# The end of each neighbourhood-attention unit joined to the start of the next, in a Hymba-style encoder block

## Chip, cores and metric

The kernel runs on one core of a Trainium2 chip. The metric is the device time of the whole program in microseconds, lower is better; all matrices are float32, and where the code says f32r a value is split into a high and a low part that TensorE multiplies in its one-pass format.

## What is computed

One layer of an encoder over two groups of tokens (1024 and 512, width 1024, each with 16 meta tokens). Its first half is one combined projection and two kinds of attention heads; the second half, a mixture of 16 experts, takes most of the time and is not touched.

```python
h = _rmsnorm(x, norm_mix)
proj = h @ w_in                                   # q, k, v of both kinds of heads
na_q, na_k, na_v, d_q, d_k, d_v = jnp.split(proj, splits, axis=-1)
# neighbourhood attention: 8 heads of 64; each query sees 8 x 16 neighbours on a grid and 16 meta tokens
s_loc = jnp.einsum('bqhd,bkqjhd->bhqkj', qr, kr) * scale + bias
s_met = jnp.einsum('bqhd,bmhd->bhqm', qr, km) * scale + meta_bias
p = jax.nn.softmax(jnp.concatenate([s_loc, s_met], axis=-1), axis=-1)
out = einsum(p_loc, vr) + einsum(p_met, vm)
# differential attention with rotary positions, then
x = x + jnp.concatenate([na_out, diff_out], axis=-1) @ w_out
x = x + _expert_choice_ffn(_rmsnorm(x, norm_ffn), ...)
```

## The kernel before

The heads are worked off in pairs. Four units (u = 0 to 3) do two neighbourhood heads each, then four units do the differential heads. While unit u attends, the projection of the next unit (uu = u + 1, up to the first differential unit, uu = 4) is computed between its steps: 12 chunks (NCH) of 384 or 416 columns, each in two halves of 12 matmuls (`project(uu, n, half, bank, banks)`, L1665), alternating between PSUM banks 6 and 7.

A neighbourhood unit has 13 steps (NS): 12 blocks of 128 queries with windows of 256 or 384 keys, and step 12, the 32 meta rows. A step n passes through five operations on four engines:

- `scores(n)` on TensorE (L1716, L1720; for the meta step L1708), into banks 0 and 1;
- on VectorE the sum with the bias and the row's extreme (L1244), and on ScalarE the exponentials (L890), both heads one after the other;
- `transposed(n)` on TensorE (L1739, L1740; meta step L1731): the weights turned, into banks 4 and 5 (window keys of head 0 and head 1) and 3 (meta keys);
- copies of the turned weights to SBUF: head 0 by ScalarE (L882), head 1 and the meta columns by VectorE (L1231, L1232);
- `weighted(n)` on TensorE (first L1753, meta values, then L1760) into bank 2, and on VectorE `na_mix_part` (L1182), which divides by the sums; SyncE stores the result (L698).

Everything is written out by hand: each engine has its own program, the order within it is the order in the code, and semaphores tie them. TensorE's loop runs over s = 1 to 13: `scores(s)`, first half of chunk s, `transposed(s-1)`, second half of chunk s, `weighted(s-1)`. There are chunks only up to s = 11. `scores(0)` and both halves of chunk 0 stand before the loop, after a wait for all 12 evacuated chunks of this unit's projection.

ScalarE's loop (L865) runs over s = 0 to 13: evacuate chunk s-1 (`evac`, L811; for the last chunk of K seven copies), split weights, copy the turned weights of step s-1, exponentials of step s. VectorE's (L1216) runs over s = 0 to 14: `evac_v`, the mix of step s-2, copies of step s-1, bias of step s, then weight splits and, in unit 3, `rotate`, which applies the rotary positions to the first differential unit's projection. Before each unit's loop VectorE waits for the last `weighted` of the unit before and makes `v_meta` (L1215).

SyncE issues all loads and stores in one order (L675 on): at s = 4, 8, 12 a slice of projection weights (`load_w`; the third waits for chunk 11), at s = 7, 10, 13 value windows for the next unit, at s = 3, 9, 13 a bias table in 13 transfers (`load_bias`), each step's store, and in unit 3 the half swaps for the rotation (`swap_halves`, L639), each of which waits for the rotation of the one before.

Of the kernel before, what the change touches and what calls it, by code (L numbers as in the profile page):

```python
# [26 lines left out]
ALU = mybir.AluOpType  # L27
ACT = mybir.ActivationFunctionType
AX = mybir.AxisListType

P = 128
D = 1024
KD = D // P
N_META = 16
GRID_W = 64
DH = 64
# [3 lines left out]
FULL = N_REAL // P  # L40
TAIL = 2 * N_META
# [5 lines left out]
UNITS = 4  # L47
# [30 lines left out]
KCOLS = tuple(n * WIN for n in KROWS)  # L78
SLOT = sum(KCOLS) + 3 * N_META
# [4 lines left out]
SLOT_DMAS = 2 * 5 + 3  # L84
CREDIT = 1
# [57 lines left out]
def build(nc, x_all, w_in, w_out, w_router, w_gate, w_up, w_down, rpb, meta_bias, lambdas, vecs,  # L143
# [12 lines left out]
    with ctx:  # L156
# [253 lines left out]
        def apart(eng):  # L410

            eng.sem_inc(passed[eng.engine], 1)
# [15 lines left out]
        def na_store(u, n):  # L428
            return NT * u + n
# [42 lines left out]
        def exps(a, w):  # L472

            mid = KCOLS[0] + N_META
            return (slice(mid - N_META - w, mid), slice(mid, mid + N_META + w))[a]
# [303 lines left out]
        def _(act):  # L779
# [11 lines left out]
            def squares(t):  # L791
                b, rows = t % 2, x_rows(t)
                if t >= 2:
                    act.wait_ge(rstd_ready, t - 1 + CREDIT)
                act.wait_ge(x_in[b], 16 * (t // 2) + 16)
                act.activation(junk[0:rows, b, :], xt[0:rows, b, :], ACT.Square,
                               scale=D ** -0.5, accum_out=ms[0:rows, b, :]).then_inc(ss_ready, 1)
# [13 lines left out]
            def evac(uu, n, bank):  # L811
# [21 lines left out]
                else:  # L833
# [10 lines left out]
                        ins = copy(qTs[uu % 2][:, N_REAL:NTOK], ps[:, off + N_REAL - c0:off + NTOK - c0], DH ** -0.5)  # L844
                    ins.then_inc(pj_evac, 1)

            squares(0)
            squares(1)
            for j in range(3):
# [14 lines left out]
            for u in range(UNITS):  # L864
                for s in range(NS + 1):  # L865
                    if 0 <= s - 1 < NCH:
                        evac(u + 1, s - 1, 6 + (s - 1) % 2)
                    if u == 0 and s in (1, 4):
                        split_wq(1, 1 + s // 4)
                    if s in (6, 10):  # L870
                        split_wq(u + 2, s // 4 - 1)
                    if u > 0 and s == 2:
                        split_wq(u + 1, 2)
                    if s >= 1:
                        n = s - 1
                        ct, kind, block = NA[n]
                        act.wait_ge(na_t, u * NS + n + 1)
                        if n >= 1:
                            act.wait_ge(na_o, u * NS + n)
                        if kind is not None:  # L880
                            w = KCOLS[kind]
                            copy(et_na[:, 0, 0:w], ps[:, 4 * BANK:4 * BANK + w]).then_inc(na_et_a, 1)  # L882
                    if s < NS:
                        ct, kind, block = NA[s]
                        rows, w = (TAIL, 0) if kind is None else (P, KCOLS[kind])
                        for a in range(2):
                            act.wait_ge(na_sb, 2 * (u * NS + s) + a + 1 + CREDIT)
                            if s >= 4:
                                act.wait_ge(na_mix, u * NS + s - 3 + CREDIT)
                            act.activation(e_na[0:rows, exps(a, w)], e_na[0:rows, exps(a, w)], ACT.Exp,  # L890
                                           bias=nmax[0:rows, a, 0:1], scale=-1.0,
                                           accum_out=ssum[0:rows, s % 4, a:a + 1]).then_inc(na_e, 1)

            def split_wo(k):

# [191 lines left out]
        def _(dve):  # L1087
# [91 lines left out]
                own.settle(dve)  # L1179
                dve.tensor_tensor(dst[:, c0:c1], dst[:, c0:c1], swp[:, 0:c1 - c0], ALU.add).then_inc(qk_rot, 1)  # L1180

            def na_mix_part(u, n):  # L1182
                rows = TAIL if NA[n][1] is None else P
                dve.wait_ge(na_e, 2 * (u * NS + n) + 2)
                own.mark(dve.reciprocal(rec[0:rows, n % 4, :], ssum[0:rows, n % 4, :]))
                dve.wait_ge(na_o, u * NS + n + 1)
                own.settle(dve)
                g = na_store(u, n)
                if g >= MIXR:
                    dve.wait_ge(mix_out[g % MIXR], 16 * (g // MIXR))  # L1190
                dve.tensor_tensor(mix[0:rows, g % MIXR, :].rearrange("p (a d) -> p a d", a=2),
                                  ps[0:rows, 2 * BANK:2 * BANK + P].rearrange("p (a d) -> p a d", a=2),
                                  rec[0:rows, n % 4, :].rearrange("p (a o) -> p a o", o=1).to_broadcast([rows, 2, DH]),
                                  ALU.mult).then_inc(na_mix, 1)

            for t in range(NT + 2):
                if t < NT:
# [11 lines left out]
            evac_v(0, 3)  # L1209
            split_wq(1, 0)  # L1210
            for u in range(UNITS):
                if u > 0:
                    dve.wait_ge(na_o, NS * u)
                dve.wait_ge(v_evac, 4 * (u + 1) + CREDIT)
                dve.tensor_tensor(v_meta[:, :], v0[0:TAIL, FULL, :], pmask[:, :], ALU.mult).then_inc(vm_ready, 1)  # L1215
                for s in range(NS + 2):  # L1216
                    n = s - 2 if u < UNITS - 1 else s - 10
                    if 0 <= n < 4:
                        evac_v(u + 1, n)
                    if 0 <= s - 2 < NS:  # L1220
                        na_mix_part(u, s - 2)
                    if 0 <= s - 1 < NS:
                        n = s - 1
                        ct, kind, block = NA[n]
                        rows = TAIL if kind is None else P
                        dve.wait_ge(na_t, u * NS + n + 1)
                        if n >= 1:
                            dve.wait_ge(na_o, u * NS + n)
                        if kind is not None:
                            w = KCOLS[kind]  # L1230
                            dve.tensor_copy(et_na[:, 1, 0:w], ps[:, 5 * BANK:5 * BANK + w])  # L1231
                        dve.tensor_copy(et_meta[:, 0:rows], ps[0:2 * N_META, 3 * BANK:3 * BANK + rows]).then_inc(na_et_d, 1)  # L1232
                    if s < NS:
                        ct, kind, block = NA[s]
                        i = 3 * u + (2 if kind is None else ct)
                        dve.wait_ge(bias_in[i % 2], 16 * SLOT_DMAS * (i // 2 + 1))
                        dve.wait_ge(na_s, u * NS + s + 1)
                        if s >= 1:
                            dve.wait_ge(na_e, 2 * (u * NS + s))
                        rows, w, k = (TAIL, 0, 0) if kind is None else (P, KCOLS[kind], kind)  # L1240
                        apart(dve)
                        for a in range(2):
                            c0 = a * SLOT + BOFF[k] + (KCOLS[0] if kind is None and a == 0 else 0)
                            dve.tensor_tensor_reduce(  # L1244
                                out=e_na[0:rows, exps(a, w)], in0=ps[0:rows, a * BANK:a * BANK + w + N_META],
                                in1=bias[0:rows, i % 2, c0:c0 + w + N_META],
                                scale=-1.0, scalar=3e38, op0=ALU.add, op1=ALU.min,
                                accum_out=nmax[0:rows, a, 0:1]).then_inc(na_sb, 1)
                    if u == 0 and s in (1, 4):
                        split_wq(1, 1 + s // 4)  # L1250
                    if s in (6, 10):
                        split_wq(u + 2, s // 4 - 1)
                    if u > 0 and s == 2:
                        split_wq(u + 1, 2)
                    if u == UNITS - 1 and 0 <= s - 2 < ROPES:
                        rotate(0, s - 2)
# [381 lines left out]
        def _(pe):  # L1638
# [57 lines left out]
                    v_rows(0, n // 3)  # L1696

            for u in range(UNITS):
                qT, kT = qTs[u % 2], kTs[u % 2]

                def scores(s):
                    ct, kind, block = NA[s]
                    pe.wait_ge(na_sb, 2 * (u * NS + s) + CREDIT)
                    if kind is None:
# [56 lines left out]
                                                v_na[:, vc, f], start=False, stop=(a == 1 and j == len(chunks) - 1))  # L1761
                    ins.then_inc(na_o, 1)

                pe.wait_ge(pj_evac, NCH * u + NCH)
                scores(0)
                for half in range(2):
                    project(u + 1, 0, half, 6, 2)
                v_at = 4 * order(u + 1).index(2) + 1
                for s in range(1, NS + 1):
                    if s < NS:  # L1770
                        scores(s)
                    if s < NCH:
                        project(u + 1, s, 0, 6 + s % 2, 2)
                    pe.wait_ge(v_evac, 4 * (u + 1) + min(max(s - v_at, 0), 4) + CREDIT)
                    transposed(s - 1)
                    if s < NCH:
                        project(u + 1, s, 1, 6 + s % 2, 2)
                    weighted(s - 1)
                    if 0 <= s - v_at < 4:
                        v_rows(u + 1, s - v_at)  # L1780
# [438 lines left out]
```

## Time and profile before

| | us |
|---|---|
| three runs | 3057.69, 3053.72, 3050.44; median 3053.72 |
| the profiled execution | 3051.2 |
| its span, first to last instruction | 3049.4 |
| neighbourhood units (from the profile) | about 95 to 503 |
| TensorE busy, of the span | 2911.2 |
| VectorE, ScalarE busy | 1924.7, 1514.5 |
| mean granted TensorE clock | 0.972 |

The profile page gives busy time by engine and by line; a timeline lists the instructions of one engine in order of start, with the idle time before one, and what ended it, in brackets. The end of a matmul is modelled, and matmuls overlap, so distances are best taken from start to start. The granted clock is 1.00 at 2.4 GHz and 0.50 at 1.2 GHz.

### The profile page before, as it was taken

Reading aid. Unit: us, or ns where it says so; the run is one execution under the profiler, and the core shown is the slowest. Engines: PE = TensorE matmul, PEld = TensorE weight load, DVE = VectorE, ACT = ScalarE, POOL = GpSimd, SP = SyncE. Lnnn points to the kernel's source line nnn. Section 1 sums busy time; section 2 is a strip of 40 time slices with the busy share of each in tenths; the row PEclk is TensorE's granted clock in tenths of the full one; section 3 lists DMA queues with packets and bytes.
Section 4 is the critical chain, followed back from the end, with each engine's and each line's share of the span. In section 5 each row is a group of like instructions: output and inputs, shape, how many; then the busy total and the mean of one; then the engine's idle time right before and its main releaser. Section 6 shows DMA issues by size and latency. Waiting matters only on the chain.

```text
span 3049.4 us, 49214 instructions
## 1 busy us (share of the span) xinstructions
PE 2911.2 (95%) x19059; PEld 2733.3 (90%) x19059; DVE 1924.7 (63%) x3139; ACT 1514.5 (50%) x2588; POOL 453.6 (15%) x361
## 2 busy tenths in 40 slices
PE   7999999999987995899999999999999999999997
PEld 6888988877765784899999999999999999999997
DVE  6222334666667337677677677677777777767775
ACT  4233322434335222456566566565665666656664
POOL 1000000000001000211321320330330231131134
PEclk9999999999999997899999999999999999999998
DMA  5322221111111343688888888888888888888887
GB/s 157 100 73 71 69 67 33 39 31 33 26 64 37 129 137 104 213 242 257 236 236 253 237 240 255 232 248 246 232 254 230 246 254 229 251 246 233 257 266 226
DMA packets 650796, 532.72 MB, mean 175 GB/s; under 512 B 32606, under 2 KB 633854, under 8 KB 650578
## 3 DMA queue, kind: packets, MB, share of 16 engines
q1 hardware_dynamic: 626114, 487.04, 54.2%
q0 software_dynamic: 24464, 42.65, 6.0%
q8 instruction: 152, 2.49, 0.3%
q14 instruction: 66, 0.54, 0.1%
HBM read 475.15 MB, written 42.74 MB: 170 GB/s over the span
## 4 chain that ended last, share of the span: by engine, by line
PE 76%; DVE 4%; DMA 1%; issue 1%; ACT 1%; POOL 1%; SPq 0%; DVEq 0%; ACTq 0%; POOLq 0%
PE ps L1993 40%; PE ps L1994 18%; PE ps L1665 5%; PE ps L1906 4%; PE ps L1835 3%; PE ps L1797 3%; PE ps L1814 1%; DVE e_df L1318 1%; PE ps L1932 1%; PE ps L1833 1%; DMA raw<-w_down_dram 1%; PE ps L1848 0%; PE ps L1894 0%; PE ps L1924 0%; ACT e_df L926 0%
## 5 line engine op out<-in xcount | busy, mean ns | idle before, releaser
L1993 PE MATMUL ps<-xe,w_hi 128*128 128x392 f32 x4096 | 1194.7, 364 | 18.2 <-DVE xe L1540 18.2
L1994 PE MATMUL ps<-xe,w_lo 128*128 128x196 f32 x4096 | 1034.5, 253 | 0.0
L1521 DVE TENSOR_TENSOR w_lo<-raw,w_hi 128x2048 fp32r<-128x2048 f32 x384 | 875.9, 2285 | 0.0
L1993 PEld LDWEIGHTS ps<-xe,w_hi 128*128 128x128 f32 x4096 | 770.1, 188 | 18.3 <-issue 18.3
L1994 PEld LDWEIGHTS ps<-xe,w_lo 128*128 128x128 f32 x4096 | 785.3, 192 | 0.0
L783 ACT ACTIVATE w_hi<-raw 128x2048 fp32r<-128x2048 f32 x384 | 732.4, 1911 | 40.1 <-DMA raw<-w_down_dram 37.2
L1993 PE MATMUL ps<-hid,w_hi 128*128 128x392 f32 x2048 | 600.6, 365 | 3.4 <-DVE hid L1526 3.4
L1994 PE MATMUL ps<-hid,w_lo 128*128 128x196 f32 x2048 | 518.0, 253 | 0.0
L2107 POOL DMA_INDIRECT residual_rows<-ye,idx_scatter x105 | 218.8, 2084 | 1190.8 <-ACT ye L783 1163.3
L1994 PEld LDWEIGHTS ps<-hid,w_lo 128*128 128x128 f32 x2048 | 393.7, 192 | 0.0
L1993 PEld LDWEIGHTS ps<-hid,w_hi 128*128 128x128 f32 x2048 | 386.1, 189 | 3.6 <-DVE hid L1526 3.6
L1557 DVE TENSOR_TENSOR gusum<-ps,part 128x392 f32<-128x392 f32 x256 | 145.1, 567 | 383.8 <-ACT part L783 383.1
L783 ACT ACTIVATE part<-ps 128x392 f32<-128x392 f32 x256 | 127.4, 498 | 452.0 <-PE ps L1994 452.0
L1665 PE MATMUL ps<-hT_hi,wq_hi 128*128 128x384 f32 (+1 forms) x768 | 284.4, 370 | 4.9 <-DVE hT_lo L1132 4.1
L1665 PE MATMUL ps<-hT_lo,wq_hi 128*128 128x384 f32 (+1 forms) x768 | 266.1, 347 | 0.0
L1665 PE MATMUL ps<-hT_hi,wq_lo 128*128 128x384 f32 (+1 forms) x768 | 265.5, 346 | 0.0
L926 ACT ACTIVATE e_df<-e_df,nmax 128x1040 f32<-128x1040 f32 (+3 forms) x112 | 112.3, 1003 | 140.4 <-DVE e_df L1318 140.4
L1665 PEld LDWEIGHTS ps<-hT_hi,wq_hi 128*128 128x128 f32 x768 | 148.3, 193 | 15.3 <-issue 6.2
L1665 PEld LDWEIGHTS ps<-hT_lo,wq_hi 128*128 128x128 f32 x768 | 148.7, 194 | 0.3
L1665 PEld LDWEIGHTS ps<-hT_hi,wq_lo 128*128 128x128 f32 x768 | 147.8, 192 | 0.4
L2095 POOL DMA_INDIRECT xg<-normed_rows,idx_gather x112 | 140.9, 1258 | 42.7 <-issue 29.3
L2046 POOL TENSOR_TENSOR rstd_d<-ms_d,half_neg 128x4 f32<-128x4 f32 (+2 forms) x3 | 9.3, 3118 | 914.0 <-DVE ms_d L1267 914.0
(195 smaller groups left out, 3233.4 us busy)
## 6 DMA issues: line engine op xcount, KB each, us to landing
raw<-w_gate_dram SPq DMA_DIRECT2D x128, 1024.0 KB, 6.0
raw<-w_up_dram SPq DMA_DIRECT2D x128, 1024.0 KB, 5.8
raw<-w_down_dram SPq DMA_DIRECT2D x128, 1024.0 KB, 5.9
wqkv<-w_in_dram SPq DMA_DIRECT2D x24, 512.0 KB, 4.1
xt<-x_all_dram SPq DMA_DIRECT2D x12, 512.0 KB, 4.6
v_na<-v SPq DMA_DIRECT2D x64, 96.0 KB, 2.3
mixed_heads<-mix SPq DMA_DIRECT2D x96, 64.0 KB
mixs<-mixed_heads SPq DMA_DIRECT2D x12, 512.0 KB, 3.8
```

Source lines behind the costliest of these rows:

```text
L783: return act.activation(out, in_, ACT.Copy, scale=scale)
L926: act.activation(e_df[0:rows, s % 2, c, 0:w], e_df[0:rows, s % 2, c, 0:w], ACT.Exp, bias=nmax[0:rows, s % 2, c:c + 1], scale=-1.0, accum_o ...
L1521: dve.tensor_tensor(w_lo[:, n % NW, :], raw[:, n % NRAW, :], w_hi[:, n % NW, :].bitcast(f32), ALU.subtract).then_inc(lo_done, 1)
L1557: dve.tensor_tensor(gusum[:, m % 2, :, :], src[:, :, 0:SLOTS], part[:, m % 2, :, :], ALU.add).then_inc(sum_done, 1)
L1665: ins = pe.matmul(ps[:, off:off + c1 - c0], wt[:, p, k, :], x[:, k, c0:c1], start=(k == 0 and j == 0), stop=(k == KD - 1 and j == 2))
L1797: ins = pe.matmul(ps[0:rows, o + j * 512:o + (j + 1) * 512], q, kT[f, (k0 + 4 * j) * P:(k0 + 4 * j + 4) * P], start=True, stop=True)
L1835: ins = pe.matmul(o, et_df[:, b, j * P:j * P + rows], v[:, k0 + j, :], start=False, stop=(j == kt - 1))
L1906: ins = pe.matmul(ps[0:rows, off:off + 512], x[:, b, k, 0:rows], w[:, k, n * 512:(n + 1) * 512], start=(k == 0 and j == 0), stop=(k == KD ...
L1993: pe.matmul(out, w_hi[:, slot, cols], x.rearrange("p h n -> p (h n)"), start=first, stop=False)
L1994: return pe.matmul(out[:, 0:SLOTS], w_lo[:, slot, cols], x[:, 0, :], start=False, stop=last)
L2095: pool.indirect_dma_start(out=xg[:, t, :], out_offset=None, in_=h_quarters, in_offset=bass.IndirectOffsetOnAxis(ap=idx_gather[:, t:t + 1], ...
L2107: pool.indirect_dma_start(out=acc_quarters, out_offset=bass.IndirectOffsetOnAxis(ap=idx_scatter[:, t:t + 1], axis=0), in_=ye[:, t, :], in_ ...
```

## The change

The four neighbourhood units become one sequence of 52 steps, g = 13u + s, on TensorE, ScalarE and VectorE.

- TensorE: in units 0 to 2, where s = 13, the next unit's `scores(0)` runs ahead of `transposed(12)`, the first half of the chunk 0 of the projection after next between the two, and its second half between `transposed(12)` and `weighted(12)`. The stretch before the loop remains for unit 0 alone. In every unit the second half of chunk 11 moves from step 11 (between `transposed(10)` and `weighted(10)`) to step 12 (between the meta step's scores and `transposed(11)`).
- ScalarE: the exponentials of the next unit's step 0 are issued at the end of s = 13.
- VectorE: the two tail rounds of units 0 to 2 are gone; the mix of step 11 and the copies of step 12 go to the next unit's round 0, the mix of step 12 to its round 1, where `v_meta` is now made too.
- SyncE's program stays as it is, and so do all transfers and all arithmetic.

TensorE's part of the diff, whole, and the core of the others:

```diff
-                pe.wait_ge(pj_evac, NCH * u + NCH)
-                scores(0)
-                for half in range(2):
-                    project(u + 1, 0, half, 6, 2)
+                if u == 0:
+                    pe.wait_ge(pj_evac, NCH)
+                    scores(0, 0)
+                    for half in range(2):
+                        project(1, 0, half, 6, 2)
                 v_at = 4 * order(u + 1).index(2) + 1
                 for s in range(1, NS + 1):
+                    ahead = s == NS and u < UNITS - 1
                     if s < NS:
-                        scores(s)
+                        scores(u, s)
+                    elif ahead:
+                        pe.wait_ge(pj_evac, NCH * (u + 2))
+                        scores(u + 1, 0)
                     if s < NCH:
                         project(u + 1, s, 0, 6 + s % 2, 2)
+                    elif s == NCH:
+                        project(u + 1, NCH - 1, 1, 6 + (NCH - 1) % 2, 2)
+                    elif ahead:
+                        project(u + 2, 0, 0, 6, 2)
                     pe.wait_ge(v_evac, 4 * (u + 1) + min(max(s - v_at, 0), 4) + CREDIT)
                     transposed(s - 1)
-                    if s < NCH:
+                    if s < NCH - 1:
                         project(u + 1, s, 1, 6 + s % 2, 2)
+                    elif ahead:
+                        project(u + 2, 0, 1, 6, 2)
                     weighted(s - 1)
```

```diff
+                    g = u * NS + s
+                    if s < NS or u < UNITS - 1:
+                        if s < NS and (s > 0 or u == 0):
+                            na_exps(g)
+                        elif s == NS:
+                            na_exps(g)
...
-                if u > 0:
-                    dve.wait_ge(na_o, NS * u)
-                dve.wait_ge(v_evac, 4 * (u + 1) + CREDIT)
-                dve.tensor_tensor(v_meta[:, :], v0[0:TAIL, FULL, :], pmask[:, :], ALU.mult).then_inc(vm_ready, 1)
-                for s in range(NS + 2):
+                tail = 2 if u == UNITS - 1 else 0
+                for s in range(NS + tail):
...
+                    g = u * NS + s
+                    if g >= 2:
+                        na_mix_part(g - 2)
+                    if s == (1 if u > 0 else 0):
+                        if u > 0:
+                            dve.wait_ge(na_o, NS * u)
+                        dve.wait_ge(v_evac, 4 * (u + 1) + CREDIT)
+                        dve.tensor_tensor(v_meta[:, :], v0[0:TAIL, FULL, :], pmask[:, :], ALU.mult).then_inc(vm_ready, 1)
+                    if 1 <= g <= NS * UNITS:
+                        na_turned(g - 1)
                     if s < NS:
+                        na_biased(g)
```

## Rows read from the trace of the kernel before

**Rows 1.** The page, part 1: busy time, share of the span, instructions.

```profile
PE 2911.2 (95%) x19059; PEld 2733.3 (90%) x19059; DVE 1924.7 (63%) x3139; ACT 1514.5 (50%) x2588; POOL 453.6 (15%) x361
```

**Rows 2.** TensorE's waits, 95 to 505 us: total, times, longest.

```profile
PE ps L1753 <- DVE et_meta L1232: 8.3, 9, 2.9
```

**Rows 3.** TensorE's timeline, end of unit 0: start, duration, line, operation [idle before].

```profile
185.31 0.43 PE L1665 MATMUL ps<-hT_hi,wq_hi 128*128 128x416 f32 x1
...
187.75 0.48 PE L1753 MATMUL ps<-v_meta,et_meta 32*128 32x128 f32 x2
...
189.65 0.24 PE L1708 MATMUL ps<-kT,qT 64*32 64x16 f32 x4
189.82 0.66 PE L1739 MATMUL ps<-ident,e_na 128*128 128x128 f32 x4
...
191.48 0.45 PE L1753 MATMUL ps<-v_meta,et_meta 32*128 32x128 f32 x2 [0.90 <-DVE et_meta L1232]
...
194.45 0.60 PE L1753 MATMUL ps<-v_meta,et_meta 32*32 32x128 f32 x2 [0.46 <-DVE et_meta L1232]
194.98 1.65 PE L1716 MATMUL ps<-kT,qT 64*128 64x384 f32 x4
...
202.05 0.92 PE L1716 MATMUL ps<-kT,qT 64*128 64x384 f32 x4
...
203.03 0.44 PE L1665 MATMUL ps<-hT_hi,wq_hi 128*128 128x384 f32 x1
...
205.24 0.82 PE L1739 MATMUL ps<-ident,e_na 128*128 128x128 f32 x6
```

**Rows 4.** Stretches: length, busy of PE, PEld, DVE, ACT, POOL; clock; DMA share, GB/s.

```profile
96.25:99.75 3.50, 3.50 (x13) 3.50 (x12) 0.41 (x2) 1.28 (x4) 0.00 (x0) 0.51 0.61 136
191.75:198.75 7.00, 6.54 (x27) 5.18 (x26) 2.00 (x9) 1.28 (x6) 0.00 (x0) 0.51 0.29 66
...
556.00:631.00 75.00, 71.75 (x466) 58.37 (x466) 55.98 (x121) 32.94 (x73) 0.00 (x0) 1.00 0.13 35
```

**Rows 5.** VectorE's timeline, the meta copies of steps 10 and 11 of unit 0.

```profile
186.06 0.27 DVE L1232 COPY et_meta<-ps 32x128 f32<-32x128 f32 x1
...
190.96 0.27 DVE L1232 COPY et_meta<-ps 32x128 f32<-32x128 f32 x1
```

**Rows 6.** ScalarE's timeline, the evacuation of chunk 11 in unit 0.

```profile
187.86 0.90 ACT L783 ACTIVATE kT<-ps 128x64 f32<-128x64 f32 x7
```

**Rows 7.** TensorE's timeline, the end of unit 1, then of unit 3.

```profile
290.19 0.24 PE L1708 MATMUL ps<-kT,qT 64*32 64x16 f32 x4
...
292.02 0.46 PE L1753 MATMUL ps<-v_meta,et_meta 32*128 32x128 f32 x2 [0.90 <-DVE et_meta L1232]
...
293.44 0.20 PE L1731 MATMUL ps<-ident,e_na 32*32 32x32 f32 x1
...
302.90 0.59 PE L1716 MATMUL ps<-kT,qT 64*128 64x384 f32 x2
...
497.60 0.66 PE L1739 MATMUL ps<-ident,e_na 128*128 128x128 f32 x4 [0.48 <-DVE v L1150]
...
502.12 0.18 PE L1731 MATMUL ps<-ident,e_na 32*32 32x32 f32 x1 [0.93 <-DVE v L1152]
```

**Rows 8.** First swaps of unit 3: SyncE's issues, their landing, VectorE's first use.

```profile
408.99 13.11 SPq L650 DMA_DIRECT2D swp<-qT  x8
...
swp<-qT SPq DMA_DIRECT2D x4, 48.0 KB, 5.4
...
418.02 0.54 DVE L1177 TENSOR_TENSOR qT<-qT,cos 128x384 f32<-128x384 f32 x1
```

**Rows 9.** TensorE's timeline, other waits: unit 0's start, and the differential attention.

```profile
93.70 0.92 PE L1716 MATMUL ps<-kT,qT 64*128 64x384 f32 x4 [0.99 <-ACT kT L783]
...
95.54 0.46 PE L1665 MATMUL ps<-hT_hi,wq_hi 128*128 128x384 f32 x1 [0.79 <-DVE wq_lo L1139]
...
625.56 0.48 PE L1833 MATMUL ps<-v,et_df 16*128 16x128 f32 x2 [1.23 <-ACT et_df L783]
```

More of the change, by code:

```diff
@@ L845, in evac, with na_exps @@
                     ins.then_inc(pj_evac, 1)
+            def na_exps(g):
+                ct, kind, block = NA[g % NS]
+                rows, w = (TAIL, 0) if kind is None else (P, KCOLS[kind])
+                for a in range(2):
+                    act.wait_ge(na_sb, 2 * g + a + 1 + CREDIT)
+                    if g >= 4:
+                        act.wait_ge(na_mix, g - 3 + CREDIT)
+                    act.activation(e_na[0:rows, exps(a, w)], e_na[0:rows, exps(a, w)], ACT.Exp,
+                                   bias=nmax[0:rows, a, 0:1], scale=-1.0,
+                                   accum_out=ssum[0:rows, g % 4, a:a + 1]).then_inc(na_e, 1)
             squares(0)
@@ L874, in _ @@
                     if s >= 1:
[L875 to L879, printed above, removed]
+                        g = u * NS + s - 1
+                        ct, kind, block = NA[s - 1]
+                        act.wait_ge(na_t, g + 1)
+                        if g >= 1:
+                            act.wait_ge(na_o, g)
                         if kind is not None:
@@ L882, in _ @@
                             copy(et_na[:, 0, 0:w], ps[:, 4 * BANK:4 * BANK + w]).then_inc(na_et_a, 1)
[L883 to L892, printed above, removed]
+                    g = u * NS + s
[4 more added lines that the diff above has]
+                            na_exps(g)
             def split_wo(k):
@@ L1180, in rotate, with na_mix_part @@
                 dve.tensor_tensor(dst[:, c0:c1], dst[:, c0:c1], swp[:, 0:c1 - c0], ALU.add).then_inc(qk_rot, 1)
[L1182 to L1186, printed above, removed]
+            def na_mix_part(g):
+                rows = TAIL if NA[g % NS][1] is None else P
+                dve.wait_ge(na_e, 2 * g + 2)
+                own.mark(dve.reciprocal(rec[0:rows, g % 4, :], ssum[0:rows, g % 4, :]))
+                dve.wait_ge(na_o, g + 1)
                 own.settle(dve)
-                g = na_store(u, n)
                 if g >= MIXR:
@@ L1192, in na_mix_part, with na_turned, na_biased @@
                                   ps[0:rows, 2 * BANK:2 * BANK + P].rearrange("p (a d) -> p a d", a=2),
-                                  rec[0:rows, n % 4, :].rearrange("p (a o) -> p a o", o=1).to_broadcast([rows, 2, DH]),
+                                  rec[0:rows, g % 4, :].rearrange("p (a o) -> p a o", o=1).to_broadcast([rows, 2, DH]),
                                   ALU.mult).then_inc(na_mix, 1)
+            def na_turned(g):
+                ct, kind, block = NA[g % NS]
+                rows = TAIL if kind is None else P
+                dve.wait_ge(na_t, g + 1)
+                if g >= 1:
+                    dve.wait_ge(na_o, g)
+                if kind is not None:
+                    w = KCOLS[kind]
+                    dve.tensor_copy(et_na[:, 1, 0:w], ps[:, 5 * BANK:5 * BANK + w])
+                dve.tensor_copy(et_meta[:, 0:rows], ps[0:2 * N_META, 3 * BANK:3 * BANK + rows]).then_inc(na_et_d, 1)
+            def na_biased(g):
+                u, (ct, kind, block) = g // NS, NA[g % NS]
+                i = 3 * u + (2 if kind is None else ct)
+                dve.wait_ge(bias_in[i % 2], 16 * SLOT_DMAS * (i // 2 + 1))
+                dve.wait_ge(na_s, g + 1)
+                if g >= 1:
+                    dve.wait_ge(na_e, 2 * g)
+                rows, w, k = (TAIL, 0, 0) if kind is None else (P, KCOLS[kind], kind)
+                apart(dve)
+                for a in range(2):
+                    c0 = a * SLOT + BOFF[k] + (KCOLS[0] if kind is None and a == 0 else 0)
+                    dve.tensor_tensor_reduce(
+                        out=e_na[0:rows, exps(a, w)], in0=ps[0:rows, a * BANK:a * BANK + w + N_META],
+                        in1=bias[0:rows, i % 2, c0:c0 + w + N_META],
+                        scale=-1.0, scalar=3e38, op0=ALU.add, op1=ALU.min,
+                        accum_out=nmax[0:rows, a, 0:1]).then_inc(na_sb, 1)
             for t in range(NT + 2):
@@ L1219, in _ @@
                         evac_v(u + 1, n)
[L1220 to L1232, printed above, removed]
@@ L1233, in _ @@
-                    if s < NS:
[L1234 to L1248, printed above, removed]
+                    g = u * NS + s
@@ L1698, in _, with scores @@
             for u in range(UNITS):
-                qT, kT = qTs[u % 2], kTs[u % 2]
-                def scores(s):
+                def scores(u, s):
+                    qT, kT = qTs[u % 2], kTs[u % 2]
                     ct, kind, block = NA[s]
```

## The prediction, made before the changed kernel ran

> **What bounds the kernel now.** I read the page first, then the list of TensorE's waits, then the timelines of TensorE, VectorE and ScalarE at the end of each unit, then the granted clock in stretches, and last SyncE's issues. On the page TensorE is busy for 95% of the span [rows 1]. The stretch that the change touches runs from about 95 to 503 us (four units of 13 steps, 0 to 12), and there TensorE waits almost nowhere: in all 52 steps the largest entry is 8.3 us, in 9 places, before the first matmul of `weighted` (L1753), which waits for VectorE's copy of the turned meta columns [rows 2]. Inside a unit TensorE runs without a gap, so only what the unit ends lose can be won.
>
> A unit end in the timeline of unit 0 [rows 3]: until 185.31 TensorE turns the weights of step 10, then runs the second half of projection chunk 11 (12 matmuls, to 187.75), then `weighted(10)`, and from 189.65 the scores of step 12 (the meta rows). No projection is left for steps 11 and 12. So `transposed(11)` at 189.82 is followed by 0.90 us of waiting and `transposed(12)` by 0.46 us. The next unit's `scores(0)` and both halves of its chunk 0 follow at 194.98, and `scores(1)` starts at 202.05. The second loss is the clock: from 191.75 to 198.75 it is granted at 0.51 of full speed, the level of 1.2 GHz [rows 4]. So a unit end costs about 1.4 us of waiting and about 3 us of matmuls at half speed. There are four such ends; the first three lead to another unit, the fourth to the differential attention.
>
> **The change part by part.** No arithmetic is added or removed. All cost is in the order, so I lay the same instructions in the new order for unit 0, at the clock of 2.4 GHz, each with its duration from the timeline.
>
> Step 11 loses its second half of chunk 11: after `transposed(10)` TensorE has nothing until VectorE has copied. VectorE's meta copy of step 10 starts at 186.06 and takes 0.27, so it ends at 186.33 [rows 5]; in step 11 of before, the copy that starts at 190.96 ends at 191.23 and the matmul follows at 191.48 [rows 3, 5], 0.25 later. So `weighted(10)` can start at 186.58, 1.27 after 185.31. Before, 2.44 us of projection hid all of that. This is a **new wait**: about 1.0 us idle once the turning has drained.
> `weighted(10)` takes 189.65-187.75 = 1.90, meta scores 0.17 (189.82-189.65), the moved half 2.44 [rows 3].
> `transposed(11)` and the wait behind it: 191.48-189.82 = 1.66, unchanged, because the half now stands ahead of the turning, not behind it [rows 3]. ScalarE's evacuation of chunk 11 (7 copies, 0.90 us [rows 6]) is now queued in front of its copy of the turned weights: it starts when the half is done, ends some 1.0 us later, and the copy then ends 1.4 us after the turning began, as VectorE's does (191.23-189.82). I take nothing for it; at most its 0.90 shows.
> `weighted(11)` at full clock: 293.44-292.02 = 1.42 [rows 7].
> `scores(0)` of the next unit 203.03-202.05 = 0.98; a half of chunk 0 205.24-203.03 = 2.21; `transposed(12)` 0.20 [rows 3, 7]; the other half 2.21; `weighted(12)` about 0.3 (0.53 at half clock, 194.98-194.45 [rows 3]).
> Sum: 1.27+1.90+0.17+2.44+1.66+1.42+0.98+2.21+0.20+2.21+0.30 = 14.76, so `scores(1)` starts at 200.07 instead of 202.05: **1.98 us won**. Unit 1 takes 302.90-290.19 = 12.71 from its meta scores to the next `scores(1)` [rows 7], unit 0 202.05-189.65 = 12.40, so unit 1 wins 0.31 more, 2.29. Unit 2's end repeats unit 0's. Together 6.2 us.
> Unit 3 has no unit behind it. It gets the new wait and the moved half but not the overlap: `weighted(10)` comes 1.17 earlier (2.44-1.27), the half adds 2.44, and it hides the 0.48 us that `transposed(11)` waits for a V copy there [rows 7]; 2.44-1.17-0.48 = **0.8 us lost**. The waits of 0.90 and 0.93 us behind it stay. Net with no fall of the clock: -6.2+0.8 = -5.4 us.
>
> What the moved work meets. VectorE at the boundary does the mix of step 11, the meta copy, then both biased scores of the new step: about 0.2+2x0.5 us after `transposed(12)`, under the 2.2 us half behind which `scores(1)` stands. ScalarE's two exponentials follow and are wanted over 3 us later. `v_meta` goes one step later and is wanted two projection halves after that. Cost nothing; without that cover each would show with its own length, at most 1.3 us.
> SyncE's program is unchanged, but three things in it move. The load of the third weight slice waits for chunk 11, now some 3 us later; its use is two steps off. The window loads and the 13 bias loads start with the end of `weighted(11)`, at about the same time as before (194.2 against 193.8), while their users come 2 us earlier. In unit 3 the first half-swap for the rotation is queued behind them: issued from 408.99, landing 5.4 us after its issues (the last of the four at about 411), thus near 416.3, and VectorE wants it at 418.02 [rows 8]. With 2 us taken off, it wants it at 416.0, so that slack is used up, but the next thing TensorE needs from VectorE comes 3 us later. Cost 0, bound 2.0 (the whole gain of that boundary).
>
> **The clock** is the cost that the timeline of before doesn't show. New: a wait of about 1.0 us after step 10's turning, with only small matmuls (`weighted`) behind it, and as before 0.9 us after step 11's. Bounds: in 556 to 631 us TensorE has waits of up to 1.23 us between long matmuls and turnings and the clock stays at 1.00; at 93.70 and 95.54 it has two, of 0.99 and 0.79 us, and the clock is at 0.51 from 96.25 for 3.50 us, after which dense matmuls bring it back [rows 4, 9]. At unit ends it stays low for 7.00 us [rows 4], since light work and waits go on. The new unit end is nearer to the start of the unit at 95 us: dense projection follows each wait within 3 us. So a fall there should cost half of 3.5, 1.7 us, and it should not come every time. With one to two falls in the seven places (four first waits, three second) I take +2.5 us; bounds 0 and four falls, 6.8.
> The Trainium skill (TensorE: Matmul & The Clock Gate, "HAM oscillation — how this bites in real kernels") says that only long idle gaps bring the clock back to half rate, and none here is as long as it asks; by that rule the new waits would cost no clock and the sum would stay at -5.4. The trace speaks against it: the clock falls after gaps of 0.90 and 0.46 us [rows 3, 4].
>
> Sum: -5.4+2.5 = -2.9 us on the profiled execution's 3051.2 (span 3049.4 and 1.8 around it), 3048.3. That execution is 2.5 us under the median of the three runs, 3053.7, whose spread is 7 us; on the median's scale 3050.8.
>
> **The rivals.**
> A. No fall of the clock at the new waits: -5.4, time 3048.3 on the median's scale. For it: 75 us of differential attention with such waits at 1.00 [rows 4, 9]. Against it: the fall at 96.25.
> B. The new waits keep what was meant to go (slower). In step 11 of every unit TensorE waits 1.0 us, the clock falls there, and it stays low through the moved half, the turning and the second wait, as the 7.00 us of before, 3.4 us lost each time, in four places: -5.4+4x3.4 = +8.2, time 3061.9. It decides as soon as a fall costs over 1.4 us in each of the four. For it: every unit end of before falls. Against: the moved half is 2.4 us of dense matmul right behind the wait, which before stood ahead of it.
> C. Short falls of 1.7 us in all four first waits: -5.4+6.8 = +1.4, 3055.1, no change.
> D. The third boundary's gain is eaten by SyncE's late swap: the forecast +2.0, 3052.8.
> E. It does less than it says: the overlap holds only at the weight slices, if bias or window loads stop `scores(1)`. Their slack is two steps of 8 us; I give it nothing apart.
>
> **How the numbers follow.** Forecast (one or two short falls) 0.45, A 0.22, B 0.08, C 0.15, D 0.10. About 0.2% (6 us) is what a measurement of this kernel can tell from no change. All but B lie within it by the sums; A is at its edge, and my terms can be 1 to 2 us off, so I give 0.20 to faster by over 0.2%, 0.72 to within, 0.08 to slower. The range takes A less 2 us for the runs' spread, and C plus 3: 3046 to 3058.
>
> **What would show each step.** Right: in the changed profile TensorE waits about 1.0 us before L1753's counterpart in step 10's `weighted`, still 0.9 in step 11's, and 0 in the meta step of units 0 to 2; from meta scores to the next `scores(1)` 11.6 us where unit 0 had 12.4, with `weighted(10)` 1.2 earlier behind its turning; low-clock stretches at the unit ends 3.5 us long and not at all four. Wrong: low stretches of 7 us at step 11 (B), a `scores(1)` that waits for VectorE or for loads (E), a longer wait in unit 3 than the 2.9 us of before [rows 2] (D), or a wait in step 11 much longer than 0.9, by ScalarE's queue.

## The result, and the profile after

| | before | changed |
|---|---|---|
| median of the first comparison (10 runs each) | 3051.11 us | 3043.78 us |
| profiled execution, its span | 3051.2, 3049.4 us | 3042.1, 3040.1 us |
| mean granted TensorE clock | 0.972 | 0.977 |

The ratio is 0.9974, with a 95% interval of 0.9965 to 0.9982: 0.26% faster. Three further comparisons of the same two kernels gave 0.9990, 0.9974 and 0.9980 (below); the mean of the four is 0.998, 6.3 us. The forecast was 2.9 us less, 3050.8, with 3046 as the lower end; the measured 3043.8 lies below it.

The page of the changed kernel, part 1, against [rows 1]:

```profile
PE 2900.0 (95%) x19059; PEld 2722.5 (90%) x19059; DVE 1924.6 (63%) x3139; ACT 1514.0 (50%) x2588; POOL 455.8 (15%) x361
```

The same 19059 matmuls keep TensorE busy for 11 us less: they run at a higher clock. And it does not wait less. Its waits of 95 to 505 us, the view of [rows 2]:

```profile
PE ps L1766 <- DVE et_meta L1211: 5.5, 6, 1.0
PE ps L1766 <- ACT et_na L783: 5.1, 4, 2.4
PE ps L1766 <- issue: 1.1, 1, 1.1
```

L1766 is L1753 of before. Ahead of `weighted` it waited 8.3 us in all, now 11.7 (5.5+5.1+1.1). The 1.1 isn't the change's: it lies at 107.60, before any unit end, and a second trace of before has 0.7 us at the same place. At the unit ends alone TensorE waited 6.9 us and now waits 9.1. The end of unit 0 in TensorE's timeline, against [rows 3]:

```profile
186.48 0.45 PE L1766 MATMUL ps<-v_meta,et_meta 32*128 32x128 f32 x2 [1.04 <-DVE et_meta L1211]
...
188.35 0.24 PE L1721 MATMUL ps<-kT,qT 64*32 64x16 f32 x4
...
190.90 0.60 PE L1752 MATMUL ps<-ident,e_na 128*128 128x128 f32 x4
...
192.51 0.46 PE L1766 MATMUL ps<-v_meta,et_meta 32*128 32x128 f32 x2 [0.90 <-ACT et_na L783]
...
193.93 0.92 PE L1729 MATMUL ps<-kT,qT 64*128 64x384 f32 x4
...
199.67 0.40 PE L1766 MATMUL ps<-v_meta,et_meta 32*32 32x128 f32 x2
200.00 0.92 PE L1729 MATMUL ps<-kT,qT 64*128 64x384 f32 x4
```

The new wait between `transposed(10)` and `weighted(10)` is there (1.04), the one between `transposed(11)` and `weighted(11)` is unchanged (0.90, now ended by ScalarE's copy, which stands behind the evacuation), and that of the meta step is gone. I call them the first and the second wait of a unit end. From the meta scores to the next unit's second scores it takes 11.65 us, forecast 11.6, where before took 12.40.

From here on I take one measure for a unit end: the time from the start of the scores of step 11 to the start of the next unit's scores of step 1, and for unit 3 to the first scores of the differential attention. The ends of units 0, 1 and 3 in the kernel before (first fence) and of units 0, 1 and 3 in the changed one (second), columns as in [rows 4]:

```profile
181.48:202.05 20.57, 19.21 (x108) 16.68 (x107) 4.99 (x25) 4.92 (x21) 0.00 (x0) 0.83 0.26 69
282.02:302.90 20.88, 19.49 (x108) 17.09 (x108) 4.99 (x25) 4.92 (x21) 0.00 (x0) 0.84 0.26 67
...
488.37:503.26 14.89, 12.15 (x83) 10.20 (x82) 5.37 (x24) 3.69 (x12) 0.00 (x0) 0.97 0.16 45
```

```profile
181.38:200.00 18.62, 16.68 (x108) 14.52 (x107) 4.60 (x23) 4.99 (x22) 0.00 (x0) 1.00 0.24 64
279.98:298.60 18.62, 16.68 (x109) 14.52 (x108) 4.60 (x23) 5.00 (x22) 0.00 (x0) 1.00 0.25 63
...
481.94:498.73 16.79, 13.50 (x84) 11.64 (x83) 5.37 (x24) 3.69 (x12) 0.00 (x0) 0.90 0.14 39
```

The gain is 1.95 us at unit 0's end (20.57-18.62), 2.26 at unit 1's (20.88-18.62), 1.95 at unit 2's. Unit 3's end loses 1.90 (16.79-14.89). So the four unit ends hold 4.3 us of the 9.3 by which the two spans differ.

At unit 0's end TensorE is busy for 2.53 us less (19.21-16.68) with the same matmuls, and idle for 0.58 us more (1.94 against 1.36).

### The profile page after: what moved, and what is told of

The parts are those of the page before. It is cut to its first block, busy times and chain, and to the rows that moved or that the text cites. A ratio compares the mean times of both kernels' runs of the same rounds, so it can differ in the third digit from the quotient of the medians.

```text
span 3040.1 us, 49247 instructions
## 1 busy us (share of the span) xinstructions
PE 2900.0 (95%) x19059; PEld 2722.5 (90%) x19059; DVE 1924.6 (63%) x3139; ACT 1514.0 (50%) x2588; POOL 455.8 (15%) x361
## 4 chain that ended last, share of the span: by engine, by line
PE 76%; DVE 4%; DMA 1%; issue 1%; ACT 1%; POOL 1%; SPq 0%; DVEq 0%; ACTq 0%; POOLq 0%
PE ps L2017 40%; PE ps L2018 18%; PE ps L1679 5%; PE ps L1930 4%; PE ps L1859 3%; PE ps L1821 3%; PE ps L1838 1%; DVE e_df L1332 1%; PE ps L1956 1%; PE ps L1857 1%; DMA raw<-w_down_dram 1%; PE ps L1872 0%; PE ps L1918 0%; PE ps L1948 0%; ACT e_df L933 0%
```

## The experiments

The theory from these rows: what the change wins at a unit end is clock, not waiting. Long projection matmuls now stand between the small ones, and the clock no longer falls to 1.2 GHz there. The rival is the plain one: overlap and waits decide, and the clock falls by chance. A second question is the size of the gain: 2.9, 4.3 or 8 us. A ratio is always that of a kernel to the one before, timed beside it.

**Only the joining.** The moved half stays where it was.

```diff
-                    elif s == NCH:
-                        project(u + 1, NCH - 1, 1, 6 + (NCH - 1) % 2, 2)
...
-                    if s < NCH - 1:
+                    if s < NCH:
                         project(u + 1, s, 1, 6 + s % 2, 2)
```

> The changed kernel, but the second half of chunk 11 stays in step 11, between the turning and the weighted sum of step 10. Theory 'waits only': the new 1.04 us wait of step 11 goes (1.27 us a unit, four units) and the 0.48 us wait of unit 3 comes back, -4.6 us against the changed kernel: about 3039, ratio to before about 0.996. Theory 'the moved half keeps the clock up': without it the light work from weighted(10) to weighted(11) is some 5 us without a long matmul, and the clock falls at every unit end as before, for 3.5 to 7 us, 1.7 to 3.4 us lost in each: -4.6 plus 5 to 14 us, about 3044 to 3053; the granted clock at the three joined ends shows stretches at 0.5.

Measured: 3045.28 us against 3049.49, ratio 0.9984 (0.9974 to 0.9995). The three joined ends:

```profile
180.74:199.75 19.01, 18.11 (x109) 15.88 (x108) 4.61 (x23) 5.11 (x22) 0.00 (x0) 0.91 0.26 70
279.71:298.71 19.00, 18.10 (x108) 15.85 (x108) 4.60 (x23) 5.09 (x22) 0.00 (x0) 0.91 0.26 68
378.68:397.70 19.02, 18.12 (x109) 15.86 (x108) 4.61 (x23) 5.12 (x22) 0.00 (x0) 0.91 0.27 71
```

TensorE waits 0.9 us at each end (19.01-18.11), 1.0 less than in the changed kernel, and an end still takes 0.4 us longer: in all three the clock fell, for about 3.5 us (1.7 us lost). The waits theory, which asked for 17.3 us (18.62-1.27), falls here. The time agrees with the clock theory: 3045.28 us, where the changed kernel in the same comparison has 3044.85.

**Only the moved half.** The kernel before with the second half of chunk 11 in step 12; the units are not joined.

```diff
+                    elif s == NCH:
+                        project(u + 1, NCH - 1, 1, 6 + (NCH - 1) % 2, 2)
...
-                    if s < NCH:
+                    if s < NCH - 1:
                         project(u + 1, s, 1, 6 + s % 2, 2)
```

> The kernel before with only one part of the change: the second half of chunk 11 moved from step 11 to step 12; the units are not joined. By waits alone it is slower: 1.27 us in units 0 to 2 and 0.8 us in unit 3, +4.6 us, about 3055.7. If the moved half shortens the light stretch so that the clock falls for less than 7 us at a unit end, up to 1.7 us a unit end comes back: 3049 to 3051, no change.

Measured: 3049.76, ratio 1.0001 (0.9993 to 1.0010).

```profile
181.59:200.52 18.93, 16.50 (x108) 14.55 (x108) 5.00 (x25) 4.81 (x21) 0.00 (x0) 1.00 0.25 64
280.49:299.41 18.92, 16.48 (x108) 14.54 (x107) 5.00 (x25) 4.81 (x21) 0.00 (x0) 1.00 0.24 60
379.38:401.17 21.79, 19.36 (x108) 16.88 (x107) 4.99 (x25) 4.81 (x21) 0.00 (x0) 0.84 0.25 62
```

With 2.4 us of waiting (18.93-16.50) an end takes 1.6 us less than before if the clock stays up, and 1.2 us more if it falls for 7 us. The moved half makes falls rarer, not impossible. In this one trace the four ends are in sum 2.0 us shorter than in the first trace of before, yet the timed runs show no gain; how often the clock falls over many executions, a single trace doesn't tell. The joining then takes the 0.49 us wait of the meta step (2.43-1.94), and puts long matmuls ahead of it.

**A fill that computes nothing.** Nothing moved, nothing joined: six extra long matmuls in the second wait, between `transposed(11)` and `weighted(11)`.

```diff
+                    elif s == NCH:
+                        for k in range(6):
+                            pe.matmul(ps[:, 6 * BANK:6 * BANK + 384], wq_hi[:, 2, k, :], hT_hi[:, k, 0:384],
+                                      start=True, stop=True)
                     weighted(s - 1)
```

> The kernel before, with 6 extra projection matmuls (128x384, about 0.175 us each, 1.05 us in all) whose result nobody reads, between the turning and the weighted sum of step 11 in each unit, where it waits 0.90 us. Nothing is joined and nothing moved. By waits alone it is as before or slower by 0.15 us a unit (3049.5 to 3050). If long matmuls amid the light work are what keeps the clock up, the low stretches of 7 us at the unit ends become rarer or shorter, worth 1.7 to 3.4 us each: 3041 to 3046.

Measured: 3043.44 against 3051.46, ratio 0.9975 (0.9964 to 0.9986), as much as the change itself gave.

```profile
190.02 0.66 PE L1739 MATMUL ps<-ident,e_na 128*128 128x128 f32 x4
190.54 1.30 PE L1780 MATMUL ps<-hT_hi,wq_hi 128*128 128x384 f32 x6
191.77 0.48 PE L1753 MATMUL ps<-v_meta,et_meta 32*128 32x128 f32 x2
```

```profile
181.68:199.63 17.95, 17.43 (x114) 15.50 (x114) 4.99 (x25) 4.92 (x21) 0.00 (x0) 1.00 0.26 67
279.60:299.02 19.42, 18.93 (x115) 16.98 (x114) 5.00 (x25) 4.92 (x21) 0.00 (x0) 0.91 0.26 67
378.98:398.49 19.51, 19.02 (x114) 16.87 (x114) 4.99 (x25) 4.92 (x21) 0.00 (x0) 0.91 0.26 69
```

`weighted(11)` starts 1.75 us after its turning began (191.77-190.02) instead of 1.66, so the fill costs 0.1 us. An end wins 2.6 us where the clock stays up (20.57-17.95) and 1.1 to 1.5 where it falls for 3.5 us. Waits can't explain this: none was hidden that anything else could use.

**A fill that is busy but small.** The same place, 16 matmuls of 128x16.

```diff
+                    elif s == NCH:
+                        for k in range(16):
+                            pe.matmul(ps[:, 6 * BANK:6 * BANK + N_META], ident[:, :], ident[:, 0:N_META],
+                                      start=True, stop=True)
                     weighted(s - 1)
```

> The kernel before, with 16 tiny matmuls (128x16, results not read) where the last experiment of this form had 6 long ones: between the turning and the weighted sum of step 11, about 1 us. If it is TensorE's idleness in the 0.90 us wait that lets the clock fall, this fill works like the long one: stretches of at most 3.5 us at the joined ends, ratio about 0.9975. If the clock goes by the long matmuls and not by the wait, it falls for 7 us at each end as in the kernel before: ratio 1.000 to 1.0005.

Measured: 3060.43 against 3051.33, ratio 1.0038 (1.0025 to 1.0051).

```profile
189.93 3.65 PEld L1780 LDWEIGHTS ps<-ident 128*128 128x128 f32 x32
190.03 3.64 PE L1780 MATMUL ps<-ident 128*128 128x16 f32 x32
193.61 0.79 PE L1753 MATMUL ps<-v_meta,et_meta 32*128 32x128 f32 x2
```

```profile
181.10:205.75 24.65, 24.19 (x141) 21.77 (x140) 4.99 (x25) 4.92 (x21) 0.00 (x0) 0.79 0.22 57
```

The fill took 3.6 us, not the 1 us that I meant: 0.22 us for each of the 16 (the trace has two records of each), and loading their weights is busy through all of it (3.65). It so lengthens the light work by 2.7 us, and its time is no measure of the clock alone. But TensorE doesn't wait between `transposed(11)` and `weighted(11)` at all, and the clock falls at all three ends, for 7 to some 10 us. So being busy is not enough to hold it up; whether a fill of small matmuls as short as the long one would help, no run shows.

**Both halves behind the turnings.** Chunk 11 gives one half to the first wait (behind `transposed(10)`) and one to the second (behind `transposed(11)`); ScalarE evacuates it after its exponentials of step 12, so that the copy which `weighted(11)` needs isn't queued behind it.

```diff
# TensorE
-                    if s < NCH:
+                    if s < NCH - 1:
                         project(u + 1, s, 0, 6 + s % 2, 2)
-                    elif s == NCH:
-                        project(u + 1, NCH - 1, 1, 6 + (NCH - 1) % 2, 2)
...
+                    elif s <= NCH:
+                        project(u + 1, NCH - 1, s - (NCH - 1), 6 + (NCH - 1) % 2, 2)
# ScalarE
-                    if 0 <= s - 1 < NCH:
+                    if 0 <= s - 1 < NCH - 1:
                         evac(u + 1, s - 1, 6 + (s - 1) % 2)
...
+                    if s == NCH:
+                        evac(u + 1, NCH - 1, 6 + (NCH - 1) % 2)
```

> The changed kernel, with the first half of chunk 11 behind the turning of step 10 and the second behind the turning of step 11, and ScalarE's evacuation of chunk 11 queued behind its exponentials of step 12. Both waits of a unit end (1.04 and 0.90 us) should be covered: 2.17 us a unit end, less 0.48 us in unit 3, -8.2 us against the changed kernel, about 3035.5, ratio to before 0.995, and no clock fall at the joined ends. Rival: scores(0) of the next unit then waits for the late evacuation of chunk 11 (about 1 us each), about 3038.

> The kernel with both halves of chunk 11 behind the turnings again, now with as many runs as the others: ratio 0.9955 as in its first comparison (13.7 us), and again no wait and no low clock at the three joined ends, 16.5 us from the scores of step 11 to the next unit's scores of step 1, where before has 20.6.

Measured: 3035.06 against 3049.49, ratio 0.9955 (0.9941 to 0.9968); then 3033.54 against 3051.46, ratio 0.9940 (0.9926 to 0.9954). It beats both kernels, the one before by 14 to 18 us.

```profile
187.10 0.66 PE L1754 MATMUL ps<-ident,e_na 128*128 128x128 f32 x4
187.59 0.27 PE L1755 MATMUL ps<-ident,e_na 128*32 128x128 f32 x1
...
190.07 0.48 PE L1768 MATMUL ps<-v_meta,et_meta 32*128 32x128 f32 x2
190.48 1.10 PE L1775 MATMUL ps<-v_na,et_na 128*128 128x64 f32 x8
191.51 0.92 PE L1731 MATMUL ps<-kT,qT 64*128 64x384 f32 x4
```

```profile
181.07:197.57 16.50, 16.50 (x108) 14.36 (x108) 4.61 (x23) 5.11 (x22) 0.00 (x0) 1.00 0.27 73
277.55:294.04 16.49, 16.49 (x108) 14.36 (x107) 4.61 (x23) 5.11 (x22) 0.00 (x0) 1.00 0.26 68
```

Of the 20.57 us of an end 16.50 are left, all of them matmuls at full clock, at all three joined ends of both traces; unit 3's end takes 13.7. The rival (a wait of `scores(0)` for the late evacuation) doesn't show: `scores(0)` at 191.51 follows `weighted(11)` without a gap.

**Unit 3 left alone.** The changed kernel, with the half moved only where a unit follows.

```diff
-                    elif s == NCH:
+                    elif s == NCH and u < UNITS - 1:
                         project(u + 1, NCH - 1, 1, 6 + (NCH - 1) % 2, 2)
...
-                    if s < NCH - 1:
+                    if s < NCH - 1 or (s == NCH - 1 and u == UNITS - 1):
                         project(u + 1, s, 1, 6 + s % 2, 2)
```

> The changed kernel, but in unit 3, which has no unit behind it, the second half of chunk 11 stays in step 11. From the scores of step 11 to the differential attention before takes 14.9 us and the changed kernel 16.8, 16.8 and 15.3 in three traces. If the moved half is what costs there, this kernel takes 14.9 again, 0.4 to 1.9 us less than the changed one, ratio to before 0.997 to 0.9985. If something of the joining costs in unit 3 (SyncE's late queue), it stays over 16 us.

Measured: 3046.02 against 3051.33, ratio 0.9982 (0.9968 to 0.9997), which can't be told from the changed kernel (0.9980 beside it). The stretch itself answers:

```profile
483.90:498.79 14.89, 12.16 (x84) 10.20 (x83) 5.37 (x24) 3.70 (x12) 0.00 (x0) 0.97 0.16 45
```

It takes 14.89 us, as before: in this trace nothing of the joining costs there, the moved half does.

**The size.** Both kernels again.

> The changed kernel again, as the partner of the three others and for a second profile. If the gain beyond the 5.4 us of waits and boundary clock is a steady one, the ratio is again near 0.9974 and the clock does not fall at the joined ends of units 0 to 2; if it was the luck of where the clock fell, falls of 1.7 us appear at one or two of the seven new waits.

> The kernel before, submitted as a kernel of its own: ratio 1.000, and a second profile of it. Theory 'every unit end of before falls': low-clock stretches of 7 us at all three inner unit ends again. Theory 'what the trace of before lost after 503 us was chance': from the first scores of the differential attention (503.26) to the end of the span it took 2546.1 us, the changed kernel's two traces took 2541.4 and 2539.9 with the same program there; a second trace of before can then be anywhere in 2540 to 2547. If the change really speeds up that later part, it is 2546 again.

> The changed kernel, to settle whether it gains 0.26% (first comparison) or 0.10% (second). By the terms of the touched stretch, which two traces show as -4.4 and -2.8 us, the mean of many executions is 3 to 5.5 us, ratio 0.9982 to 0.999; a ratio of 0.997 again would mean a steady gain that these terms lack.

> The changed kernel a fourth time, since its three ratios were 0.9974, 0.9990 and 0.9974. Three traces give the touched stretch (scores of step 2 of unit 0 to the differential attention) as 4.5, 2.8 and 5.8 us shorter than two traces of before. If that is all the gain, the ratio is 0.998 to 0.999; 0.9975 or less again would leave 1 to 3 us that the touched stretch does not hold.

Measured: changed 0.9990 (0.9980 to 1.0001), 0.9974 (0.9963 to 0.9985) and 0.9980 (0.9968 to 0.9993); before against itself 1.0004 (0.9993 to 1.0014). One of these traces of the changed kernel has the fall that the forecast counted on, at unit 2's end, after the first wait; it costs 1.5 us (20.08-18.62):

```profile
379.11:399.19 20.08, 18.14 (x108) 15.82 (x107) 4.60 (x23) 4.99 (x22) 0.00 (x0) 0.92 0.22 58
```

Four more traces, for the part behind the touched stretch, where three of the four traces of the changed kernel (2540 to 2541 us) were 4.7 us and more shorter than both of before, and the fourth (2546.9) was not:

> The changed kernel, one look, for the part it doesn't touch: from the differential attention's first scores to the end, 2541.4, 2539.9, 2546.9 and 2540.4 us in four traces, 2546.1 and 2548.8 in the two traces of before, with the same program. If the change speeds that part up (fewer clock falls at the unit ends near 750 us), it is 2540 to 2541 again and no fall stands near 750 us. If it was chance: 2540 to 2549, either way.

> The kernel before, one look, same question: 2546 to 2549 with a fall near 757 us if the later part depends on the change; anywhere from 2540 to 2549, with and without that fall, if it is chance. The three inner unit ends each show 7 us at half clock.

> As the first look at the changed kernel: 2540 to 2541 and no fall near 750 us if the later part depends on the change, 2540 to 2549 if not. At its joined ends no fall, or one of 3.5 us.

> As the first look at the kernel before: 2546 to 2549 if the later part depends on the change, 2540 to 2549 if not; three falls of 7 us at the unit ends.

The later part took 2547.1 and 2548.3 us in the changed kernel and 2544.9 and 2547.4 in the one before. Here are 745 to 765 us of the first of these traces of the changed kernel, then of the first of before:

```profile
745.00:765.00 20.00, 20.00 (x131) 16.73 (x130) 7.63 (x23) 3.32 (x10) 0.00 (x0) 0.74 0.03 9
```

```profile
745.00:765.00 20.00, 18.27 (x151) 14.36 (x150) 11.31 (x31) 6.60 (x17) 0.00 (x0) 1.00 0.04 12
```

Now the changed kernel has the falls there and before has none. The program is the same there, and its length goes with the clock: the same 16127 matmuls keep TensorE busy for 2437.7 us in the shortest of the ten traces (2540.0) and for 2447.7 in the longest (2548.8). That speaks for chance and doesn't prove it: three of six traces of the changed kernel are the short kind, none of four of before. The expectation that before always falls for 7 us at a unit end missed too; two of its ends in that trace:

```profile
181.51:200.87 19.36, 17.97 (x109) 15.84 (x108) 5.00 (x25) 4.92 (x21) 0.00 (x0) 0.91 0.27 72
280.83:300.24 19.41, 17.99 (x108) 15.72 (x108) 5.00 (x25) 4.92 (x21) 0.00 (x0) 0.91 0.25 67
```

All traces together (four of before, six of the changed kernel), in us:

| | before | changed | difference |
|---|---|---|---|
| an inner unit end, mean | 20.50 (12 ends: 10 falls of 7, 2 of 3.5) | 18.70 (18 ends: 1 fall of 3.5) | -1.80, three times: -5.4 |
| unit 3's end, mean | 15.26 (14.89 to 16.37) | 16.29 (15.26 to 16.81) | +1.0 |
| before unit 0's end, and inside the units | 425.0 | 425.8 | +0.8 |
| from the differential attention on | 2546.8 (2544.9 to 2548.8) | 2544.0 (2540.0 to 2548.3) | -2.8, not shown to be the change's |
| span | 3048.6 | 3042.2 | -6.4 |

## Why the prediction was wrong, step by step

Two stretches of before bear on it that the prediction doesn't show. The first lies inside unit 3, the second right behind the 75 us that it took as the example of a clock that stays up:

```profile
451.76 0.76 PE L1753 MATMUL ps<-v_meta,et_meta 32*128 32x128 f32 x2 [2.87 <-DVE et_meta L1232]
...
629.38 3.08 PE L1848 MATMUL ps<-kT,qT 64*128 64x16 f32 x52
```

```profile
451.25:458.25 7.00, 6.49 (x24) 5.46 (x25) 4.40 (x13) 1.94 (x6) 0.00 (x0) 0.51 0.22 56
632.00:639.00 7.00, 7.00 (x35) 6.71 (x35) 1.83 (x8) 0.40 (x2) 0.00 (x0) 0.51 0.03 9
```

- **Where the time is lost** was right for the stretches that the change moves: a small part in waits and the larger in the clock. "Inside a unit TensorE runs without a gap" was not: the longest wait, 2.87 us, lies in the middle of unit 3, with 7 us at half clock behind it. The change leaves it nearly as it was (2.4 us), so the sum doesn't suffer.
- **The order laid out for unit 0** was right to a tenth: 1.98, 2.29 and 1.98 us forecast, 1.95, 2.26 and 1.95 measured; the new wait 1.04 ("about 1.0"), the old one 0.90, the meta step's none.
- **Unit 3**: 0.8 lost without a fall forecast; 0.4 measured where no fall came (15.26 and 15.34 against 14.89), 1.9 where one came, in four traces of six.
- **The clock is the step that failed.** The sum took +2.5 us for one to two falls in seven places. Six traces of the changed kernel have five falls: one at 18 first waits of the joined ends, none at their second waits (one in the variant that leaves unit 3 alone), four at the six first waits of unit 3. They cost 1.2 us per execution, so the term was twice too large. One fall was priced nearly rightly (1.7; measured 1.5), but they were feared in the wrong places, because the prediction compared the waits with the start at 95 us. What goes with a fall is the work around the wait: in the joined ends 2.4 us of projection lies right behind the first wait's light work, and 2.2 behind the second's; without the moved half the clock fell at three ends of three. In unit 3 turnings of V lengthen the light work behind the first wait by 0.4 us. Without falls the ends give -5.6 us in the mean of all traces (forecast -5.4); with them -4.4, where -2.9 was forecast.
- **The example of a steady clock** misled it. In the 75 us from 556 to 631 TensorE waits up to 1.23 us without a fall, but 1 us behind them the clock falls, after a row of 64x16 matmuls 3 us long and with no wait in the 3.7 us before. A wait's length is a poor sign of a fall in either direction.
- **What the moved work meets** held: no wait for bias, windows or weights came at the joined ends. Rival D is refuted: SyncE's first half swap was issued at 404.65 and VectorE's first use, at 411.88, came straight behind its weight split; unit 3 from step 1 to step 11 took 84.74 us, before 84.92.
- **Rival A**, no fall, was nearer than the forecast; B, the slower one, never showed: no fall of 7 us at a joined end. The rule of the Trainium skill (TensorE: Matmul & The Clock Gate, "HAM oscillation — how this bites in real kernels"), that only long idle gaps bring the clock down, gave A's sum; yet the clock fell with gaps of 0.9 us (only the joining) and with none at all in the place of the second wait (the small fill), so its sum was near for another reason. Of the two gaps that the prediction set against the rule, 0.90 and 0.46 us, only the first stands ahead of the fall: the second came at 194, when the clock had been low since 191.75.
- **The level** is the second term that was off, and the larger: the sum was put on the median of the three runs shown, 3053.7, and ten runs have 3051.1. Of the 7.0 us between forecast and measured median 2.6 lie there, 1.5 at the unit ends, and 2.9 are open. From 3051.1 the same range would have been 3043.4 to 3055.4, with the measured 3043.8 just inside.

What stays open: the four comparisons average 6.3 us, the unit ends hold 4.4. The rest is no larger than the differences between single traces of the later part, and isn't settled.

## What to carry to other kernels

Where TensorE is nearly always busy, read the granted clock beside the waits: here a change that lengthened the waits at the unit ends by 2.3 us made the kernel 6 us faster, and six useless long matmuls in each unit did as well as the whole reordering. Keep back a piece of dense work for each run of turnings and small matmuls, and put it into the wait itself, between the operation that feeds the other engines and the one that needs their answer; ahead of both it keeps the clock but hides nothing. Then see in which queue its own evacuation stands; that part was changed together with the halves and not tested by itself.

## What the runs showed of the hardware

At the unit ends the clock fell for about 3.5 us, which made an end 1.5 us longer (20.08 against 18.62), or for 7 us, 2.9 longer (21.79 against 18.93); part of a long fall goes by in waits. It fell around runs of turnings and small matmuls, with waits of 0.9 us and without any. The same kernel's runs spread over 13 to 18 us (3038 to 3051 for the changed one), and identical stretches of program differ by up to 9 us between traces of these two kernels, for no other reason visible than these falls; a single pair of profiles (9.3 us here) says little about a gain of 4. A 128x16 float32 matmul took 0.22 us in a row of 16 whose weight loads followed each other without a gap, more than the 0.175 us of a 128x384 one in the one-pass format.
